# Strassen-type down projection: two output pairs side by side, eight operand homes, sums kept in PSUM

## The edit

The down passes run in an order of their own. Two passes (two pairs of output tiles) are interleaved, product by product, except for the last two passes. The order of the products becomes 0, 4, 6, 3, 1, 5, 2. Eight homes hold the moving operands instead of seven and a spare: the first operand of a new chunk goes to the free one, the others to homes that the products before them leave. Products 1 and 2 accumulate in the PSUM bank of product 0, product 5 in the bank of product 3, and each read of a bank is added to `h` directly: eight adds for a pass, and no copy by ACT. Pairs of passes alternate between two assignments of banks. The weight sums S3 and S4 lie in other places, so that the two halves of a weight load are waited for, and issued, separately.

```diff
-USUAL, DOWN, FINAL = (0, 1, 2, 3, 4, 5, 6), (0, 1, 2, 3, 4, 6, 5), (0, 1, 2, 3, 6, 4, 5)
-UPPER_AT = (2, 3, 4, 6, 7, 8, 9)
-LOWER_AT = ((2, 3), (3, 4), (5, 5), (6, 7), (7, 8), (9, 9), (10, 11))
+USUAL, DOWN = (0, 1, 2, 3, 4, 5, 6), (0, 4, 6, 3, 1, 5, 2)
+ROLE = ({0: 1, 4: 0, 6: 3, 3: 2, 1: 1, 5: 2, 2: 1}, {0: 0, 4: 1, 6: 2, 3: 3, 1: 0, 5: 3, 2: 0})
+ADDS = {0: ((0, 0),), 4: ((0, 0),), 6: ((1, 0),), 3: ((1, 1),), 1: ((0, 1),), 5: ((0, 1),), 2: ((1, 0), (1, 1))}
+SLOT = {4: ((0, 1, 2, 3, 4, 5, 6), (7, 0, 1, 2, 3, 4, 5), (6, 7, 0, 1, 2, 3, 4), (5, 7, 0, 4, 6, 1, 2)),
+        3: ((0, 1, 2, 3, 4, 5, 6), (7, 0, 1, 2, 3, 4, 5), (6, 7, 0, 4, 5, 1, 2))}
...
+    seq = [(n, i) for n in range(NA) for i in USUAL]
+    for n in range(NA, N, 2):
+        if n < N - 2:
+            seq += [(m, i) for i in DOWN for m in (n, n + 1)]
+        else:
+            seq += [(m, i) for m in (n, n + 1) for i in DOWN]
...
+    load_at, upper_at, lower_at = {}, {}, {}
+    for t in range(C):
+        q0 = first_of[t]
+        for p in range(7):
+            if t == 0:
+                freed, lower = q0 - 7 + p, q0 + max(p - 2, 2 * p - 3)
+            elif p == 0:
+                freed, lower = first_of[t - 1] + 9, first_of[t - 1] + 16
+            else:
+                was = slot_of[t - 1].index(slot_of[t][p])
+                freed = q0 - 14 + 2 * was + 1
+                lower = max(q0 + 2 * p - 8, freed + 5)
+            load_at.setdefault(freed, []).append((t, p))
+            upper_at.setdefault(lower - 2, []).append((t, p))
+            for side in range(2):
+                lower_at.setdefault(lower - 1 + side, []).append((t, p, side))
...
+                        if in_up(n):
+                            if r == 3:
                                 sp.wait_ge(s["plo"], 7 * n + 7)
                                 load_pair(n + 2)
+                        else:
+                            if r == 3:
+                                sp.wait_ge(s["plo"], at[n, 0] + 1)
+                                sp.wait_ge(s["ssum"], nth_sum[n, 3])
+                                load_half(n + 2, 0)
+                            if r == (4 if n < N - 2 else 3):
+                                sp.wait_ge(s["plo"], at[n, 2] + 1)
+                                load_half(n + 2, 1)
...
-                    m = n - NA
-                    if i == 3:
-                        dve.wait_ge(s["added"], 3 * m + 3)
-                        h = quad(n, 1, right)
-                        tt(h, h, bank(n, 3), ALU.add).then_inc(s["c22"], 1)
...
-                def add_to(n, quadrant, what, sem):
-                    h = quad(n, *quadrant)
-                    tt(h, h, what, ALU.add).then_inc(s["added"], 1)
+                    for quadrant in ADDS[i]:
+                        m, side = quadrant
+                        h = quad(n, m, (left, right)[side])
+                        if wait_add[n, i, quadrant]:
+                            dve.wait_ge(s["added"], wait_add[n, i, quadrant])
+                        tt(h, h, bank(n, ROLE[(n - NA) // 2 % 2][i]), ALU.add).then_inc(s["added"], 1)
```

More of the change, by code:

```diff
@@ L485, in back @@
     N = NA + 4 * len(chunks)
[L486 to L489, removed]
+    C = len(chunks)
+    slot_of = SLOT[C]
     in_up = lambda n: n < NA
@@ L492, in back @@
     depth = lambda n: 4 if in_up(n) else chunks[chunk(n)][1]
[L493 to L511, removed]
+    begins = lambda n: n >= NA and (n - NA) % 4 < 2
@@ new lines, in back @@
+    order = lambda n: USUAL if in_up(n) else DOWN
+    seq = [(n, i) for n in range(NA) for i in USUAL]
[4 more added lines that the diff above has]
+            seq += [(m, i) for m in (n, n + 1) for i in DOWN]
+    at = {what: q for q, what in enumerate(seq)}
+    first_of = [7 * (NA + 4 * t) for t in range(C)]
+    nth_add, last_read, wait_read, wait_add, row_at = {}, {}, {}, {}, {}
+    count = 0
+    for n, i in seq[7 * NA:]:
+        bank_no = 4 * ((n + 1) % 2) + ROLE[(n - NA) // 2 % 2][i]
+        wait_read[n, i] = last_read.get(bank_no)
+        for quadrant in ADDS[i]:
+            where = ((n - NA) % 4, *quadrant)
+            count += 1
+            wait_add[n, i, quadrant] = nth_add.get(where, 0)
+            nth_add[where] = count
+            last_read[bank_no] = count
+            row_at[2 * ((n - NA) % 4) + quadrant[0]] = count
@@ new lines, in back @@
+    sum_at = {}
+    for n in range(NA, N):
+        pair = n < N - 2
+        for m, i, lead in ((1, 3, 7), (2, 1, 7), (3, 2, 9 if pair else 7), (4, 5, 6)):
+            q = at[n, i] - lead
+            if n == N - 2 and m < 3:
+                q += 2
+            sum_at.setdefault(q, []).append((n, m))
+    nth_sum = {(n, m): 4 * n + m for n in range(NA) for m in (1, 2, 3, 4)}
+    for q in sorted(sum_at):
+        for what in sum_at[q]:
+            nth_sum[what] = len(nth_sum) + 1
+    load_at, upper_at, lower_at = {}, {}, {}
@@ L513, in back @@
+    nth_upper = {what: k + 1 for k, what in enumerate(w for q in sorted(upper_at) for w in upper_at[q])}
+    nth_lower = {what: k + 1 for k, what in enumerate(w for q in sorted(lower_at) for w in lower_at[q])}
     with stage(nc, name, *BACK) as s:
@@ L522, in back @@
         F = lambda ap: ap.bitcast(F32)
[L523 to L529, removed]
-        def moving(n, i):
[L533 to L537, removed]
+        places = [(c.hi[:, 0:4, left], c.lo[:, 0:4, left]), (area[:, 6, :, :], area[:, 2, :, :]),
+                  (area[:, 5, :, :], area[:, 1, :, :]), (area[:, 4, :, :], area[:, 0, :, :]),
+                  (c.hi[:, 4:8, left], c.lo[:, 4:8, left]), (c.hi[:, 4:8, right], c.lo[:, 4:8, right]),
+                  (area[:, 7, :, :], area[:, 3, :, :]), (c.hi[:, 0:4, right], c.lo[:, 0:4, right])]
+        tot = [area32[:, 4, 0:2, :], area32[:, 4, 2:4, :]]
+        buf = [area32[:, 0, 0:2, :], area32[:, 0, 2:4, :]]
+        def moving(n, i):
+            return places[USUAL.index(i) if in_up(n) else slot_of[chunk(n)][DOWN.index(i)]]
         Y = [c.hi32[:, 2 * m:2 * m + 2, right] for m in range(2)]
@@ L542, in back @@
         stored = [Y[0][:, 0, :], tee[1], Y[0][:, 1, :], tee[0], Y[1][:, 0, :], Y[1][:, 1, :], tee[2]]
[L543 removed]
+        u2 = c.lo32[:, 3, right]
         bank = lambda n, b: s.psum[:, 4 * ((n + 1) % 2) + b, :]
@@ L559, in factor @@
             kk, what = depth(n), FACTOR[i]
-            temp = lambda m: sq[:, 512 * m:512 * m + 512].rearrange("p (k e) -> p k e", e=P)
-            where = {"A11": (one, 0), "S4": (one, 0), "A21": (one, 1), "S3": (one, 1), "A12": (two, 0), "A22": (two, 1)}
+            if in_up(n) or (n - NA) % 2 == 0:
+                temp = lambda m: sq[:, 512 * m:512 * m + 512].rearrange("p (k e) -> p k e", e=P)
+            else:
+                temp = lambda m: (c.inv[:, left] if m else r1[:, :]).rearrange("p (k e) -> p k e", e=P)
+            where = {"A11": (one, 0), "A21": (one, 1), "A12": (two, 0), "A22": (two, 1)}
+            where["S3"], where["S4"] = ((one, 1), (one, 0)) if in_up(n) else ((two, 1), (two, 0))
             if what in where:
@@ L565, in factor @@
             return temp(0 if what == "S1" else 1)[:, 0:kk, :]
-        landed = lambda n: (s["raw1" if n % 2 == 0 else "raw0"], 32 * (n // 2 + 1))
+        landed = lambda n, half: (s[("one", "two")[half] + str((n + 1) % 2)], 16 * (n // 2 + 1))
         with nc.Block() as block:
@@ L571, in _, with load_half, refill @@
             def _(sp):
-                def load_pair(n):
[L573 to L582, removed]
+                def load_half(n, half):
+                    to = raw_set(n)[half]
+                    if in_up(n):
+                        src = up[:, 4 * half:4 * half + 4, 2 * P * (n + 1):2 * P * (n + 2)]
+                    else:
+                        r, kk = chunks[chunk(n)]
+                        at = 2 * P * ((n - NA) % 4)
+                        src = down[:, half, r:r + kk, at:at + 2 * P]
+                    sp.dma_start(to[:, 0:depth(n), :], src).then_inc(landed(n, half)[0], 16)
+                def load_pair(n):
+                    for half in range(2):
+                        load_half(n, half)
+                def refill(nth, p):
                     r, kk = chunks[nth]
-                    lo = moving(NA + 4 * nth, i)[1]
-                    sp.dma_start(F(lo[:, 0:kk, :]), hidden[i, r:r + kk].rearrange("k p t -> p k t"))\
-                      .then_inc(s[f"op{i}"], 16)
+                    lo = moving(NA + 4 * nth, DOWN[p])[1]
+                    sp.dma_start(F(lo[:, 0:kk, :]), hidden[DOWN[p], r:r + kk].rearrange("k p t -> p k t"))\
+                      .then_inc(s[f"op{p}"], 16)
                 for it in range(ready, KD):
@@ L601, in _ @@
                 load_pair(1)
[L602 to L613, removed]
-                            sp.wait_ge(s["kept"], 112 * R)
[L615 to L622, removed]
@@ new lines, in store @@
+                def store(pair):
+                    sp.wait_ge(s["tee"], 4 * pair + 4)
+                    for i in range(7):
```

(177 more changed lines are left out.)

126 lines of the change are left out of this document (17 added, 109 removed).

## What the kernel has to compute

```python
m = rmsnorm(h, norm_mlp_g[l]) @ w_mlp_up[l].astype(h.dtype)
h = h + jnp.square(jax.nn.relu(m)) @ w_mlp_down[l].astype(h.dtype)
```

## Where the time went without the edit

| what | value |
|---|---|
| time, median of 3 runs | 4308.93 us (4307.52 to 4310.24) |
| the profiled execution's own time | 4307.43 us |
| its span | 4305.4 us |
| mean granted PE clock, share of full speed | 0.935 |
| PE busy | 3713.3 us (86%) |
| PE weight load busy | 3069.0 us (71%) |
| DVE busy | 2858.2 us (66%) |
| ACT busy | 1621.3 us (38%) |
| POOL busy | 1409.4 us (33%) |
| HBM traffic | 110 GB/s over the span |

### One profiled run, no edit

One profiled execution on the slowest core, in us unless ns is written; L12 is line 12 of the kernel. 1 busy time (PEld: TensorE's weight loads), 2 busy tenths in 40 slices (PEclk: granted clock), 3 DMA queues, 4 the chain that ended last, 5 costly groups with the idle time before them and its releaser, 6 DMA issues. The chain is left out here.

```text
span 4305.4 us, 47248 instructions
## 1 busy us (share of the span) xinstructions
PE 3713.3 (86%) x17562; PEld 3069.0 (71%) x17562; DVE 2858.2 (66%) x3143; ACT 1621.3 (38%) x2163; POOL 1409.4 (33%) x1128
## 2 busy tenths in 40 slices
PE   9965999899989986756999989999943979998997
PEld 8953878677768776645888867768733957886775
DVE  3677577777854556355587777844768446777776
ACT  2503433433522234244433333453154554333343
POOL 1110255445512210200255545522120513554453
PEclk9987999999999998878999999999966989999998
DMA  4310144533333322342122344222272541445341
GB/s 134 102 50 20 49 138 158 193 128 126 103 126 113 110 87 57 88 143 102 57 100 94 110 159 135 88 79 93 84 186 40 152 143 57 160 140 181 127 168 67
DMA packets 433720, 478.75 MB, mean 111 GB/s; under 512 B 106228, under 2 KB 321780, under 8 KB 433496
## 3 DMA queue, kind: packets, MB, share of 16 engines
q1 hardware_dynamic: 424136, 441.56, 32.0%
q10 hardware_dynamic: 9360, 34.21, 2.0%
HBM read 324.13 MB, written 151.57 MB: 110 GB/s over the span
## 5 line engine op out<-in xcount | busy, mean ns | idle before, releaser
L190 POOL TENSOR_TENSOR w_wlo<-w_raw,w_whi 128x1024 fp32r<-128x1024 f32 x52 | 136.7, 2628 | 630.2 <-ACT w_whi L184 630.2
L795 POOL TENSOR_TENSOR c_whi<-c_tot,c_whi 128x512 fp32r<-128x512 f32 (+1 forms) x132 | 201.7, 1528 | 214.7 <-ACT c_whi L649 214.7
L795 POOL TENSOR_TENSOR c_wlo<-c_raw,c_wlo 128x512 fp32r<-128x512 f32 (+1 forms) x124 | 184.5, 1488 | 213.1 <-ACT c_wlo L649 212.9
L190 POOL TENSOR_TENSOR c_wlo<-c_raw,c_whi 128x1024 fp32r<-128x1024 f32 x39 | 100.7, 2581 | 382.2 <-ACT c_whi L184 382.2
L219 PE MATMUL c_acc<-c_hi,w_whi 128*128 128x512 f32 x480 | 193.4, 403 | 11.2 <-POOL w_wlo L190 11.2
L838 PE MATMUL c_acc<-c_hi,c_whi 128*128 128x512 f32 x420 | 168.5, 401 | 34.6 <-DVE c_lo L1109 34.6
L219 PE MATMUL c_acc<-pair,w_whi 128*128 128x348 f32 (+1 forms) x512 | 177.8, 347 | 20.6 <-POOLq L164 20.6
L838 PE MATMUL c_acc<-pair,c_whi 128*128 128x512 f32 x466 | 182.5, 392 | 11.5 <-DVE pair L1109 10.2
L220 PE MATMUL c_acc<-c_lo,w_whi 128*128 128x512 f32 x480 | 188.4, 392 | 0.0
L221 PE MATMUL c_acc<-c_hi,w_wlo 128*128 128x512 f32 x480 | 188.4, 392 | 0.0
L838 PE MATMUL c_acc<-pair,c_wlo 128*128 128x512 f32 x466 | 181.8, 390 | 2.3 <-DVE pair L1109 1.3
(11 more groups left out here) (746 smaller groups left out, 11544.2 us busy)
## 6 DMA issues: line engine op xcount, KB each, us to landing
hidden<-c_hi SPq DMA_DIRECT2D x172, 256.0 KB, 2.9
c_lo<-hidden SPq DMA_DIRECT2D x37, 1024.0 KB, 8.9
pair<-hidden SPq DMA_DIRECT2D x33, 1024.0 KB, 5.5
hidden<-c_lo SPq DMA_DIRECT2D x129, 256.0 KB, 2.8
proj<-c_tot ACTq DMA_DIRECT2D x49, 512.0 KB, 2.6
w_raw<-in_w_in SPq DMA_DIRECT2D x48, 512.0 KB, 4.4
c_tot<-in_w_ff SPq DMA_DIRECT2D x32, 512.0 KB, 5.4
c_raw<-in_w_ff SPq DMA_DIRECT2D x32, 512.0 KB, 4.8
```

Source lines behind the costliest of these rows:

```text
L190: pool.tensor_tensor(s.wlo[b][:, 0:kt, :], raw[:, 0:kt, :], s.whi[b][:, 0:kt, :].bitcast(F32), ALU.subtract).then_inc(s.lo[b], 1)
L795: pool.tensor_tensor(slot[:, 4:4 + kk, :], factor(n, i), F(slot[:, 0:kk, :]), ALU.subtract)\
```

## Expected

PE bounds the down passes, waiting at chunk starts for DVE's low parts (95 us, worth about 128 us). Of 128 us, 20 stay at the turn and 15 come as new waits: 93 us off, 4216 us, between 4192 and 4256.

## Timing with the edit

New time over old: 0.9819, so faster.

| what | before | after |
|---|---|---|
| time, median | 4309.59 us (4307.52 to 4317.23, 4 runs) | 4233.31 us (4230.13 to 4234.41, 4 runs) |
| ratio, 95% interval | | 0.9819 (0.9802 to 0.9836) |
| profiled execution's span | 4305.4 us | 4228.2 us |

The kernel became 1.8% faster, 76 us. Of the predicted 93 us, 76 came.

The account below looks back on a forecast made before the run.

Parts of the forecast that it names:

- the turn: Step from up to down passes: half of the 128 us loss; a third, about 20 us, was to stay.
- The factor of 1.35: Starts of new chunks: 25.5 us lost for 18.9 us idle, so 95 us of waits are worth about 128 us.
- The later chunks: Chunk starts after the first: nearly all of their loss, about half of the 128 us, was to go.
- new waits: Elsewhere in the kernel: some 15 us of new short waits were to appear.
- head start: After the first chunk: eight homes let an operand be loaded some eight products (2.7 us each) before use.
- The lighter adds: DVE in each down pass: eight PSUM reads, 5.4 us, instead of 7.6 us of adds and reads.
- The other side: Late half weight loads: 6.5 us PE wait in each of 22 pairs adds 143 us, 4324 us; slower: chance 0.06.

## Afterwards

### Why the prediction was nearly right

**The main cause.** At the start of a chunk DVE had to prepare an operand for each product and could not do it in the 2.72 us that PE needs for one. It was busy for 29.70 of 29.80 us in the first pass of the second chunk of block 1, and PE waited. Two passes worked together use each operand twice, so that DVE has 5.44 us for it. In the changed kernel the same chunk runs with PE busy for 76.00 of 76.00 us. With the two passes put one after the other again, and all else of the change kept, the kernel took 4290.8 instead of 4233.3 us: 57 of the 76 us were gone. I call loss what a product takes beyond 0.2267 us for each matmul, idle time and slow clock together. The loss at the chunks after the first went from 62.0 us before to 16.6 us, and back to 62.3 us with one pass at a time: 46 of the 57 us. Another 7 us lie in the first two down passes; the rest lies outside the down passes, and no run shows that it comes from the passes. With one pass at a time PE's waits had another form than before: 35 us for low parts and 30.5 us until DVE had read a PSUM bank that the next product was to accumulate in. Both are DVE being late, but the second is there only because sums are kept in PSUM. Two passes together with the old adds from SBUF were not run, so what the pairing would give by itself is not shown.

**What bounds the kernel.** That PE is the bound between the starts of the chunks, and waits at the starts for DVE's low parts (95 us in three blocks, worth 128 us with the slow clock), was right as a sum: product by product, the down passes of the kernel before lost 131.5 us. It was not DVE's rate in all of it: one wait in each block, 32.4 of the 95 us together, had a late load behind it (see the turn, below). The factor of 1.35 from idle time to lost time held; all idle time there was 96.6 us. Slow clock after a wait is part of it: in the first down pass PE stood still from 848.3 to 859.3 us, the granted clock was 0.50 of full speed from 851.1 to 864.6 us, the lower of its two levels, 1.2 GHz, and the 30 matmuls from 842 to 865 us were 10.08 us of busy time, where at full clock they take 30 x 0.2267 = 6.8 us.

**The later chunks.** I expected "nearly all" of their half to go, and the size was right: 62.0 us became 16.6, where I had left 15 us for new waits. The reason was wrong in part. I put first that with eight homes an operand can be loaded some eight products before it is used. That is hardly more than in the kernel before, which loaded seven products ahead, and it is not what the change does: it loads up to fifteen ahead. Nor does the head start matter. With the loads held back to eight products before use, and the low parts to three or four, instead of up to fifteen and about eight, the kernel took 4228.6 us, no more than the changed one. What counts is that each operand is used twice in a row, so that DVE has two products' time for it; the prediction has the pairing only as a head start for the loads. Loading early even did harm where an operand with a late home stood in DVE's queue beside low parts that were not yet needed: 3.75 us of PE standing still in the last chunk.

**The lighter adds.** I counted 2.2 us less DVE work in a pass (7.6 to 5.4 us) as a second source. It is a small one. As much DVE work, put back as idle sums into the kernel with one pass at a time, cost 12.6 us (4303.4 against 4290.8); 5.4 us a pass put on the changed kernel cost 17 us. But with one pass at a time the lighter adds, the order of the products and the eighth home together brought nothing at the later chunks (62.3 us lost against 62.0 before): the new waits for DVE's reads of PSUM stand against what DVE saved. With two passes together DVE has room: at 69.83 of 76 us busy, PE still had no gap.

**The turn: the term that was mis-sized.** The turn is the step from up to down passes, counted here as the first two down passes, where the operands of the first chunk arrive. I let two thirds of the 64 us there go and 20 us stay. The loss there was 69.5 us before and 34.1 us after, so 14 of the 17 us between the 4216 us predicted and the 4233 us measured are this term. I named a right culprit for what stays: the weights of the second down pass are needed after one product now, and ACT waits in order. It stood still for 11.21 us until they had landed. With the weights asked for ahead of two operands this wait was 5.13 us and the kernel took 4224.3 us, 9 us less; what makes up the rest of the 34.1 us is not isolated. What I did not see is why the turn had been so dear before. One operand of the first chunk (product 6) had its home in the place from which the last hidden sums were still being stored. Its load was issued at 850.4 us, after those stores; ACT waited 16.75 us for it and PE 11.05 us, and in the other two blocks ACT 16.4 and 19.1 us and PE 10.7 and 10.6 us. In block 1 DVE itself stood idle for 8.73 us of that time. Of the 35 us that went at the turn, 28 are gone with one pass at a time too. Moving only that operand's home in the kernel before, in two of the three blocks, brought 14.7 us; by the same amount a third block would make about 22 us. So at the turn most of the gain is the free home for that operand, not the two passes together. That it accounts for all 28 us is not shown.

**The other side.** I gave the late half of a weight load as the way to a slower kernel. It did not come: the second chunk had no gap at all, and the waits of PE for split weights came to about 10 us in the whole kernel.

**The sum.** Loss taken away 131.5 (I said 128), left at the turn 34.1 (20), left elsewhere 16.6 (15): 80.8 us instead of 93. About 4 us more were lost in a stretch of 963 us between two blocks, of which the change touches only the first microseconds.

### What to carry to other kernels

When a slower engine prepares operands for a faster one, compare its whole work for one operand with the time that the faster engine spends on that operand. If it is more, reuse each operand for more work before asking for the next; loading earlier does not mend a rate, and work queued early on an engine that runs in order can stand before work that is due. Before crediting a wait to a busy engine, follow it back to the DMA issue: one buffer still waiting to be stored cost more here (14.7 us in two blocks) than the work that the lighter adds took from DVE (12.6 us in three).

### What the runs showed of the hardware that was not expected

- **A DVE add with both inputs in SBUF waits for a POOL instruction that is already running.** The low part of an operand (128x1024, two SBUF inputs) took 1.21 to 1.22 us in the kernel before where no POOL instruction overlapped it (22 of 147), and also where the POOL instruction began after it (57, 1.21 to 1.23 us). Where a POOL instruction was running when it began (68) it took 2.16 us on average, up to 2.33: in each of them what that instruction had left, and 1.08 to 1.09 us. The changed kernel has 39 such cases, with the same 1.08 to 1.09 us. So DVE does not go slower beside POOL, it stands behind it. Adds that read PSUM took 0.68 us either way. Kernel before, DVE and then POOL, where DVE's end comes 1.09 us after that of the first POOL instruction:

```profile
1103.77 2.32 DVE L1109 TENSOR_TENSOR c_lo<-c_lo,c_hi 128x1024 fp32r<-128x1024 f32 x1
```

```profile
1102.89 2.11 POOL L795 TENSOR_TENSOR w_whi<-w_raw,w_whi 128x512 fp32r<-128x512 f32 x1
1105.52 1.72 POOL L795 TENSOR_TENSOR w_wlo<-w_raw,w_wlo 128x512 fp32r<-128x512 f32 x1 [0.52 <-ACT w_wlo L649]
```

  By the Trainium skill, page "GPSIMD Engine Reference", section "1. Specifications", POOL shares its SBUF interfaces with VectorE and contends with instructions of VectorE that have two SBUF inputs; the traces agree, with the 1.21 and 2.16 us above. The added 208-column adds show it too: 0.36 us where no POOL instruction overlapped them (32), 0.78 us on average where one did (276). So the seven of them that I added to each pass of the changed kernel came to 5.4 us instead of the 2.2 to 2.5 that I had meant.
- **Accumulating in PSUM ties PE to DVE's reads.** With one pass at a time PE waited 30.5 us for DVE's adds to `h`, nearly half of its 65.7 us of idle time in the down passes, and with DVE work added 33.2 us. In the kernel before, which copied and added in SBUF, these waits were 1.2 us, and with two passes together, which put other products between a bank's read and its next use, 1.0 us.
- **Equal stretches of code need not take equal time.** The 963 us between the down passes of block 1 and the up passes of block 2 took from 963 to 976 us in eight kernels, one profile each, that differ there only in the first microseconds. Two of them have the same code there to the last line: 963.3 and 969.0 us. Effects of a few us in the whole time are not to be read from one profile.
